# The last 12 taps of the last convolution chunk made by GpSimd instead of VectorE

## The edit

DVE makes the taps 0 to 18 of the last chunk, by the same schedule: five a step in steps 10 to 12, three in step 13, none in steps 14 and 15. POOL makes the taps 19 to 30 behind its own two chunks, into a tile (`rope[:, 0, :]`) that is no longer read, and signals. After the attention's last step DVE waits for that signal and adds the two parts.

```diff
+POOL_TAPS = 19
...
                 pool.drain()
                 pool.sem_inc(conv_pool, 1)
+
+            rest = rope[:, 0, :]
+            pool.wait_ge(last_gated, 1)
+            for k in range(POOL_TAPS, TAPS):
+                to = rest if k == POOL_TAPS else tap[:, k % 2, :]
+                nc.gpsimd.tensor_scalar(to, ubuf[:, LAST_C, k:k + T],
+                                        par[:, CW + LAST_C * TAPS + k:CW + LAST_C * TAPS + k + 1], 0.0, ALU.mult, ALU.add)
+                if k > POOL_TAPS:
+                    pool.drain()
+                    nc.gpsimd.tensor_tensor(rest, rest, to, ALU.add)
+            pool.drain()
+            pool.sem_inc(conv_pool, 1)
...
                 if s == CONV_STEP:
                     gate_values(LAST_C)
                     first_tap(LAST_C)
+                    dve.sem_inc(last_gated, 1)
                 elif s > CONV_STEP:
-                    for k in range(1 + (s - CONV_STEP - 1) * CONV_TAPS, min(TAPS, 1 + (s - CONV_STEP) * CONV_TAPS)):
+                    for k in range(1 + (s - CONV_STEP - 1) * CONV_TAPS, min(POOL_TAPS, 1 + (s - CONV_STEP) * CONV_TAPS)):
                         add_tap(LAST_C, k)
+            dve.wait_ge(conv_pool, 3)
             dve.drain()
-            dve.sem_inc(conv_dve, 1)
+            y = hnT[:, 4 + LAST_C, :]
+            nc.vector.tensor_tensor(y, y, rope[:, 0, :], ALU.add).then_inc(conv_dve, 1)
```

More of the change, by code:

```diff
@@ L308, in decoder_block @@
         raw_ready, rot_ready, rope_done, v_copied = sems("raw_ready rot_ready rope_done v_copied")
-        gate_out, conv_dve, conv_pool, part_ready, part_out = sems("gate_out conv_dve conv_pool part_ready part_out")
+        gate_out, conv_dve, conv_pool, last_gated, part_ready, part_out = sems(
+            "gate_out conv_dve conv_pool last_gated part_ready part_out")
         ln_sum, ln_stat, ln_y, ln_sq, ln_used = sems("ln_sum ln_stat ln_y ln_sq ln_used")
```

## The computation

```python
def conformer_conv(a, b, conv_w, conv_b, ln_g, ln_b):
    u = a * jax.nn.sigmoid(b)
    up = jnp.pad(u, ((0, 0), (CONV_KERNEL - 1, 0), (0, 0)))     # CONV_KERNEL = 31
    y = lax.conv_general_dilated(up, conv_w[:, None, :], ..., feature_group_count=C) + conv_b
    return jax.nn.silu(layer_norm(y, ln_g, ln_b))
...
    attn = sliding_window_attention(q, k, v, attn_sinks[l])
    conv = conformer_conv(ga, gb, conv_w[l], conv_b[l], conv_ln_g[l], conv_ln_b[l])
    mixed = jnp.concatenate([rms_norm(attn, attn_out_g[l]), rms_norm(conv, conv_out_g[l])], axis=-1)
    h = h + mixed @ w_out[l]
    h = h + peer_ffn(rms_norm(h, norm_ffn_g[l]), peer_w_q[l], peer_sub_keys[l], peer_u[l], peer_v[l])
```

## Baseline

| what | value |
|---|---|
| time, median of 3 runs | 2944.59 us (2939.79 to 2950.62) |
| profiled execution, its own time / its span | 2951.76 us / 2950.0 us |
| granted TensorE clock over the span | 0.967 |
| PE, DVE, ACT, POOL busy | 95%, 80%, 33%, 55% |
| granted clock from 300 to 380 us | 0.50 |
| DVE busy in 340 to 360 / 380 to 400 us | 18.16 / 8.18 us |
| POOL busy in 300 to 320 / 340 to 440 us | 19.41 / 0 us |
| POOL scaled copy of a tap (L495), mean | 1660 ns |
| POOL addition of a tap (L498), mean | 2694 ns |
| DVE subtraction of 128x1024 behind the attention (L1014), x4 | 4.63 us |

### Its profile

The page is one execution under the profiler, slowest core; times in us unless marked ns, Lnnn a source line. Parts: engine busy times, 40 slices in busy tenths (PEclk is TensorE's granted clock), DMA queues, the critical chain, the costliest instruction groups (busy, mean ns, idle before and its releaser), DMA issues.

```text
span 2950.0 us, 33748 instructions
## 1 busy us (share of the span) xinstructions
PE 2793.9 (95%) x12016; PEld 2147.7 (73%) x12016; DVE 2346.9 (80%) x3821; ACT 977.2 (33%) x1335; POOL 1610.1 (55%) x1235
## 2 busy tenths in 40 slices
PE   7999689999799999999889999999999999999998
PEld 3546544688588888888667777777777777777776
DVE  2786943577999888888578988888889888888886
ACT  2014242311245656665222232322323223222233
POOL 1999500011012656565357777777777777777640
PEclk9999589999899999999989999999999999999999
DMA  3110010212346999999988888888889888888983
GB/s 122 36 50 36 22 43 0 79 44 79 135 157 198 321 323 345 335 333 330 356 327 299 314 297 304 316 298 312 303 297 320 293 306 309 299 314 290 314 293 140
DMA packets 253976, 685.16 MB, mean 232 GB/s; under 512 B 31984, under 2 KB 97648, under 8 KB 248432
## 3 DMA queue, kind: packets, MB, share of 16 engines
q0 software_dynamic: 104448, 335.81, 33.0%
q1 hardware_dynamic: 83568, 313.65, 29.5%
q10 hardware_dynamic: 65792, 33.56, 3.9%
HBM read 611.60 MB, written 71.30 MB: 231 GB/s over the span
## 4 chain that ended last, share of the span: by engine, by line
PE 57%; DVE 25%; DMA 8%; issue 4%; DVEq 3%; POOL 2%; ACT 2%; SPq 0%; ACTq 0%; POOLq 0%
PE ps L1627 21%; PE ps L1619 14%; PE ps L1550 6%; DMA vring<-in_u_tab,idsA 6%; DVE ps L1240 6%; DVE hnT L921 4%; PE ps L1478 3%; PE ps L1592 3%; PE ps L1387 2%; DVE ul L1213 2%; DVE lx L1087 2%; DMA u_raw<-in_uT 2%; DVE vring L1257 1%; PE ps L1347 1%; POOL vring L542 1%
## 5 line engine op out<-in xcount | busy, mean ns | idle before, releaser
L554 POOL DMA_INDIRECT vring<-in_v_tab,idsA x512 | 557.3, 1089 | 317.7 <-DVE ps L1240 180.3
L1240 DVE SCALAR_TENSOR_TENSOR ps<-vring,hsel,ps 128x1024 f32<-128x1024 f32 x508 | 652.6, 1285 | 15.3 <-DVE ps L1240 0.5
L529 POOL DMA_INDIRECT hsel<-hidden,idsE x384 | 440.4, 1147 | 124.6 <-issue 109.2
L1627 PE MATMUL ps<-vh,wh 128*128 128x512 f32 x1024 | 403.0, 394 | 27.2 <-DVE wl L1307 27.2
L1619 PE MATMUL ps<-xh,uh 128*128 128x512 f32 x1024 | 408.4, 399 | 11.6 <-DVE ul L1213 10.9
L1627 PE MATMUL ps<-vh,wl 128*128 128x512 f32 x1024 | 405.7, 396 | 0.0
L1619 PE MATMUL ps<-xh,ul 128*128 128x512 f32 x1024 | 404.9, 395 | 0.0
L1627 PE MATMUL ps<-vl,wh 128*128 128x512 f32 x1024 | 404.5, 395 | 0.0
L1619 PE MATMUL ps<-xl,uh 128*128 128x512 f32 x1024 | 402.8, 393 | 0.0
L1592 PE MATMUL ps<-hx,xh 128*128 128x512 f32 x768 | 313.1, 408 | 38.4 <-DVE lx L1087 33.0
L859 ACT CAST vh<-v_raw 128x1024 fp32r<-128x1024 f32 x128 | 134.1, 1048 | 602.2 <-PE ps L1627 597.8
(11 more groups left out here) (188 smaller groups left out, 5003.5 us busy)
## 6 DMA issues: line engine op xcount, KB each, us to landing
xraw<-in_uX SPq DMA_DIRECT2D x128, 512.0 KB, 6.6
u_raw<-in_uT SPq DMA_DIRECT2D x128, 512.0 KB, 7.3
v_raw<-in_v_tab SPq DMA_DIRECT2D x128, 512.0 KB, 5.5
gates<-gbuf ACTq DMA_DIRECT2D x16, 2048.0 KB, 20.5
gt<-gates SPq DMA_DIRECT2D x32, 1024.0 KB, 7.5
hidden<-hst SPq DMA_DIRECT2D x93, 256.0 KB, 8.3
wqbuf<-in_w_q SPq DMA_DIRECT2D x16, 512.0 KB, 3.4
vring<-in_v_tab,idsA POOLq DMA_INDIRECT x512, 5.6
```

The lines of the kernel that those rows point to most:

```text
L529: nc.gpsimd.indirect_dma_start(out=hsel[:, n, k:k + 1], out_offset=None, in_=hidden_items, in_offset=bass.IndirectOffsetOnAxis(ap=idsE[:, ...
L554: nc.gpsimd.indirect_dma_start(out=vring[q % VS][:, :], out_offset=None, in_=v_rows, in_offset=bass.IndirectOffsetOnAxis(ap=idsA[:, n, k:k ...
L1240: nc.vector.scalar_tensor_tensor(out=bank2(6), in0=vring[slot][:, :], scalar=w, in1=bank2(6), op0=ALU.mult, op1=ALU.add).then_inc(cb_done, 1)
L1627: last = mm(ps[:, 2 + k % 4, :], w[:, c, tt * P:(tt + 1) * P], v[:, c, dh * 512:(dh + 1) * 512], start=c == 0 and w is wh and v is vh, sto ...
```

## On the chip

The kernel needs nearly the same time, 0.43% more.

| | before | after |
|---|---|---|
| time, median | 2943.45 us (10 runs) | 2956.21 us (9 runs) |
| profiled execution, its own time / its span | 2951.76 / 2950.0 us | 2954.17 / 2952.4 us |
| granted TensorE clock over the span | 0.967 | 0.966 |
| POOL busy from 330 to 370 us | 4.30 us | 38.47 us |
| DVE busy from 330 to 370 us | 36.67 us | 38.20 us |

The ratio after to before is 1.0043, 95% interval 1.0031 to 1.0055: the kernel became 12.8 us slower, with an interval of 9.1 to 16.2 us (2943.45 us times the two bounds less one). The two profiled executions differ by less, 2.4 us, because the one of before took 8 us more than its median and the one of after 2 us less than its own. The traces are therefore compared inside the attention, each from the start of step 12's softmax part, 332.16 us before and 331.50 us after.

The account below looks back on a forecast made before the run. VectorE was taken to set the attention's pace, slowed by GpSimd beside it: last softmax part 7.2 us late plus about 1.3 us for the addition, about +8.5 us, with no slack behind; forecast 2953 us, range 2942 to 2963 us.

Parts of the forecast that it names:

- The overlap costs about 8 us a full step: Attention steps 12 and 13: beside POOL, DVE takes 18.71 us for step 12 and 13.95 for step 13 with three taps.
- The last softmax part starts 7.2 us late: Attention, step 15: after step 14 without taps (6.78 us), the last softmax part starts at 371.6 us against 364.41.
- What follows the last softmax part keeps its length: End of the attention and after: a chain on TensorE and DVE without slack to take up the delay; no size given.
- GpSimd ends near 384 us and nobody waits: End of the attention: POOL needs 49.5 us for its taps, ending near 384, before the attention does near 389.
- The addition costs 1.3 us: Between the last weighted output and the sums of rows: DVE's addition of the two parts adds about 1.3 us.
- The sum of +8.5 us: Whole kernel: last softmax part 7.2 us late plus about 1.3 us for the addition, together about +8.5 us.
- the likeliest case: Whole kernel: time stays within 0.5% of the kernel before, chance 0.82.
- The way to the other side, 2930 us: Attention: POOL collides little with DVE, up to 16.1 us go, less the addition, ending near 2930 us; no separate chance.

## Looking back

### Why the prediction was right, and where it was off

The kernel became slower, by 0.43%, and the main cause is this: GpSimd's twelve taps run beside VectorE's, and beside them VectorE's step 12 of the attention takes 18.89 us instead of 10.62. With GpSimd's instructions shrunk to 16 columns, and all else as in the change, the kernel took 2937.7 us, 0.9975 of the kernel before (2945.9 us in the runs beside it); with them at full size it takes 2956.2 us, 1.0043 of the kernel before (2943.5 us in the runs beside that one). In the traces the full-size work costs 16.0 us between step 12's softmax part and TensorE's sums of rows behind the attention, against 6.45 us that the move gave with the tiny instructions. About 1.8 us of each figure, an estimate, are a higher TensorE clock in the run with the tiny instructions (0.67 instead of 0.50 from 350 to 360 us); the rest of the 16.0 is VectorE slowed by GpSimd.

- **The overlap costs about 8 us a full step.** Predicted: 18.71 us for step 12 and 13.95 for step 13 with three taps. Measured: 18.89 and 13.50. Right. That the overlap costs this by itself was shown by letting VectorE make all 31 taps while GpSimd made its twelve for nothing: the kernel took 2965.6 us, and the sums of rows came 22.7 us later than before the change.
- **The last softmax part starts 7.2 us late.** Measured: 5.6 us (37.87 us behind step 12's, against 32.25). Step 14, without taps, was priced at the 6.78 us that a softmax part had beside GpSimd in step 11, and took 5.48. The step is right in its sign and 1.6 us too large.
- **What follows the last softmax part keeps its length.** This step was missed: the sum took it for granted. From that start to the last weighted output it took 19.59 us, before 16.92. The chain does not go through the last softmax part but through the one before it, behind which TensorE must still weigh three times, one round with ScalarE every 6.48 us; before, it was two times behind the last one. An early start of step 15 is worth nothing there (its probabilities lay ready for 7.1 us), and 2.67 of the 5.16 us that step 14 gained are given back. The two misses, 1.6 us too much and 2.67 too little, nearly cancel, and that is luck.
- **GpSimd ends near 384 us and nobody waits.** It ended at 381.90 us, 7.6 us ahead of the addition. Right.
- **The addition costs 1.3 us.** The sums of rows started 1.84 us behind the last weighted output, before 0.57; with the addition left out it was 0.58 again, so it costs 1.27. Right.
- **The sum of +8.5 us.** The trace has +9.6 us where the sums of rows start, and +9.3 us in absolute start times at the query stage. The medians say +12.8 us with an interval of 9.1 to 16.2, so the sum of 8.5 lies just below the interval and the 9.6 of the trace inside it; against the 23 later runs of the kernel before the median is 10.3 us more. The time stayed within 0.5%, as the likeliest case had it.
- **The way to the other side, 2930 us.** It supposed that up to 16.1 us of taps would go from the path, though the prediction itself says that only seven of the twelve (7 x 1.34 = 9.4 us) lie ahead of the last softmax part. The run with shrunken GpSimd taps shows that this was out of reach even with the overlap nearly gone: 6.45 us were gained, 7.7 without the addition. Two taps less in step 13 brought 2.9 us of that. The five of step 14 brought 4.8, because from its softmax part on the three weighings set the end, and not VectorE.

How the two slow each other can be read from the rows of the changed kernel. GpSimd's scaled copy takes 1.12 us alone and 2.09 between VectorE's taps, its addition 2.35 and 3.13; VectorE's tap takes 1.28 us alone, in the kernel before, and up to 3.22 beside GpSimd. A small VectorE instruction on 128x4 values that starts at 352.99 us ends at 353.96, and GpSimd's addition, begun at 351.61, ends at 353.95; the next one, begun at 354.04, ends at 355.07, with GpSimd's copy at 355.05. Both of VectorE's end within 0.02 us of GpSimd's. The Trainium skill, SBUF — State Buffer, section "SBUF: two separate sides", says that VectorE and GpSimd share a pair of ports as an exclusive lock, which whoever starts first keeps for the whole instruction, and that VectorE needs it where an instruction has two inputs in SBUF, against a GpSimd instruction that reads SBUF, or runs in a two-port mode. The trace agrees: taps and small instructions of VectorE waited, while its reduction (one SBUF input, 1.22 us) and the scaling of the scores out of PSUM (1.21 us) were not longer beside GpSimd. The small instruction begun at 354.04 has one input in SBUF, and no row shows in which mode it ran. The ports themselves are in no row here.

### What to carry to other kernels

A second engine is no relief if its work slows the first one: here seven VectorE taps fewer on the path, 9.4 us of work, brought 6.45 us with the addition paid, and twelve GpSimd taps beside the remaining ones took 16.0. Before moving elementwise work to GpSimd, look for a stretch of the same trace in which both engines already run, and price the neighbours of the moved work by it, as steps 10 and 11 allowed here. Also follow the chain past the last instruction made earlier: where the rounds behind it hang on an earlier one, the gain stops there.

### What the runs showed of the hardware that was not expected

- A VectorE instruction on only 128x4 values took 1.03 us beside GpSimd and 0.17 to 0.19 without it (L980 in the changed kernel and in the one with shrunken GpSimd taps): what this short instruction paid for was the other engine's (GpSimd's copy of 1.12 us) and not its own length.
- Halving GpSimd's work did not lessen the delay, in one trace of each kernel (10.8 us with six taps, 9.6 with twelve): the first six taps fall mostly on step 12, in which VectorE still makes five taps, and the last six mostly on steps from which its taps were taken.
- The two engines can meet in another phase: in step 12, with the same instructions up to there, VectorE took 18.89 us in the changed kernel's execution and 19.92 in that of the kernel without the addition and in that of the kernel with all 31 taps on VectorE. What sets the phase stays open.
